# A hybrid decoder layer in fp32: sixteen buffers for the streamed weights, low halves on one engine, and a weaker wait before the decay factors

### What is the reference?

```python
h  = rms_norm(x, attn_norm_g)
z  = h @ w_in                     # 1024 x 2560: q, k, v of attention; r, k, v, w, a, g of RWKV
A  = sliding_window_attention(q, ka, va, sinks)            # 8 heads of 64, 2 of keys
R  = rwkv7_time_mix(...)          # per token: S = S*w + (S a) b^T + v k^T;  y = S r
x  = x + concat([A, R]) @ w_out                            # 1024 x 1024
x  = x + square(relu(rms_norm(x, mlp_norm_g) @ w_up)) @ w_down   # 1024 x 4096, 4096 x 1024
return rms_norm(x, final_norm_g)
```

### What was edited?

It has three parts, and a fourth that only renames.

1. All low halves of the 72 pieces are written by VectorE, at the place where it or GpSimd had them before. `on_pool` and GpSimd's `split_piece` are gone.
2. Seven more raw buffers (`EXTRA = 7`), for the pieces alone. They lie in SBUF where the recurrence has nothing: three where h of the first nine units was, four that are free once all units are projected. The buffers of the tail (h3, u and others) are laid out anew around them. `slot_of` gives a piece its buffer, `loads_before` counts the loads on it for the semaphore.
3. GpSimd's `pc` of tile t waits for one state less: for the first chunk of tile t-2 (`2 * t - 3`), no longer for both.
4. Semaphores of small steps in a row (rs_mean, rs_root, rs_diag and others) are merged into one that counts.

```diff
+EXTRA = 7
+SLOTS = [2, 3, 4, 5, 6, 7, 8, 9, 10, 11, 0, 1, 12, 13, 14, 15]
+
+def slot_of(q):
+
+    return q % RAW if q < N_IN else SLOTS[(q - N_IN) % len(SLOTS)]
...
-def on_pool(m):
-
-    return m % 3 == 2
...
             def load_w(q):
-                if q >= RAW:
+                s = slot_of(q)
+                if q >= N_IN + len(SLOTS):
+                    wait_low(sp, q - len(SLOTS))
+                elif s >= RAW:
+
+                    sp.wait_ge(proj_full, units_done(N_ALL if s < RAW + 3 else N_IN, 2))
+                elif q >= N_IN:
+                    wait_low(sp, s + RAW * ((N_IN - 1 - s) // RAW))
+                elif q >= RAW:
                     wait_low(sp, q - RAW)
...
-            for q in range(1, N_IN + RAW):
+            for q in range(1, N_IN + len(SLOTS)):
                 load_w(q)
...
                 b = t % 2
-                need("state", 2 * (t - 1))
+                need("state", 2 * t - 3)
                 TT_(pc[b][:, 0::CHUNKS], pe_[b][:, 0::CHUNKS], pm[b][:, 1::CHUNKS]).then_inc(done["pc"], 1)
...
             def split_piece(m):
 
-                if not on_pool(m):
-                    dve.wait_ge(w_hi_ok, m + 1)
-                    TT_(w_lo[m % RING][:], w_raw[(N_IN + m) % RAW][:], w_hi[m % RING][:].bitcast(F32), ALU.subtract)\
-                        .then_inc(low_v, 1)
+                dve.wait_ge(w_hi_ok, m + 1)
+                TT_(w_lo[m % RING][:], w_raw[slot_of(N_IN + m)][:], w_hi[m % RING][:].bitcast(F32), ALU.subtract)\
+                    .then_inc(low_v, 1)
```

### What does the profiler show before the change?

One profiled execution on the slowest core, in us unless ns is written; L12 is line 12 of the kernel. 1 busy time (PEld: TensorE's weight loads), 2 busy tenths in 40 slices (PEclk: granted clock), 3 DMA queues, 4 the chain that ended last, 5 costly groups with the idle time before them and its releaser, 6 DMA issues.

```text
span 520.6 us, 14461 instructions; the slowest of 8 cores (516.6 to 520.6 us)
## 1 busy us (share of the span) xinstructions
PE 468.6 (90%) x6096; PEld 403.1 (77%) x6096; DVE 360.7 (69%) x559; ACT 226.2 (43%) x401; POOL 240.2 (46%) x220
## 2 busy tenths in 40 slices
PE   3999999999998899999999999899996888889884
PEld 2777888888987788889898988688784677678753
DVE  2937344655976879677787877574547699988993
ACT  2770000102251435444445545237424578577752
POOL 4868842323574443554545353620113346456542
PEclk9999999999998999999999999899978799999998
DMA  8994141111631000000000000101205589999951
GB/s 230 250 251 160 42 121 42 41 42 40 196 129 42 3 4 3 4 3 4 4 3 5 3 4 4 42 4 42 89 34 166 172 274 323 327 328 302 342 192 40
DMA packets 16047, 56.01 MB, mean 108 GB/s; under 512 B 2160, under 2 KB 2160, under 8 KB 15984
## 3 DMA queue, kind: packets, MB, share of 16 engines
q1 hardware_dynamic: 15984, 55.09, 33.9%
HBM read 54.56 MB, written 0.52 MB: 106 GB/s over the span
## 4 chain that ended last, share of the span: by engine, by line
PE 61%; DVE 19%; issue 7%; POOL 6%; ACT 4%; DMA 2%; SPq 0%; POOLq 0%; DVEq 0%; ACTq 0%
PE bank L1390 18%; PE bank L1439 15%; DVE w_lo L1056 8%; PE bank L1395 4%; PE bank L1701 4%; PE bank L1704 3%; PE bank L1362 3%; PE bank L1698 3%; PE bank L1645 3%; DMA w_raw<-in_x 2%; POOL bt L839 2%; POOL aa L839 2%; DVE state L1183 2%; ACT w_hi L495 2%; PE bank L1658 1%
## 5 line engine op out<-in xcount | busy, mean ns | idle before, releaser
L1056 DVE TENSOR_TENSOR w_lo<-w_raw,w_hi 128x1024 fp32r<-128x1024 f32 x48 | 88.4, 1881 | 15.1 <-ACT w_hi L495 15.1
L839 POOL TENSOR_TENSOR w_lo<-w_raw,w_hi 128x1024 fp32r<-128x1024 f32 x24 | 63.0, 2626 | 67.6 <-ACT w_hi L495 67.6
L495 ACT ACTIVATE w_hi<-w_raw 128x1024 fp32r<-128x1024 f32 x72 | 75.3, 1059 | 26.9 <-PE bank L1704 24.8
L763 POOL TENSOR_TENSOR wu_lo<-w_raw,wu_hi 128x512 fp32r<-128x512 f32 (+1 forms) x20 | 44.4, 2222 | 56.7 <-ACT wu_hi L495 56.5
L495 ACT ACTIVATE wu_hi<-w_raw 128x1024 fp32r<-128x1024 f32 x20 | 21.0, 1056 | 92.7 <-PE bank L1390 68.7
L1390 PE MATMUL bank<-h_hi,wu_hi 128*128 128x512 f32 x144 | 47.5, 393 | 0.5 <-DVE h_lo L975 0.5
L1439 PE MATMUL bank<-X,LT 64*64 64x64 f32 (+1 forms) x1280 | 47.4, 220 | 0.6 <-DVE zkv L1018 0.5
L1390 PE MATMUL bank<-h_lo,wu_hi 128*128 128x512 f32 x144 | 47.0, 389 | 0.0
L1390 PE MATMUL bank<-h_hi,wu_lo 128*128 128x512 f32 x144 | 46.9, 389 | 0.0
L495 ACT ACTIVATE X<-bank 128x256 f32<-128x256 f32 x64 | 24.5, 384 | 51.7 <-PE bank L1439 49.1
L1439 PEld LDWEIGHTS bank<-X,LT 64*64 64x64 f32 x1280 | 42.1, 134 | 3.9 <-issue 0.8
(11 more groups left out here) (233 smaller groups left out, 1103.5 us busy)
## 6 DMA issues: line engine op xcount, KB each, us to landing
w_raw<-in_w_rest SPq DMA_DIRECT2D x72, 512.0 KB, 7.2
w_raw<-in_w_units SPq DMA_DIRECT2D x20, 512.0 KB, 5.6
w_raw<-in_x SPq DMA_DIRECT2D x8, 512.0 KB, 12.3
x<-in_x_own SPq DMA_DIRECT2D x1, 512.0 KB, 3.9
gf_s<-in_g_final SPq DMA_DIRECT2D x1, 512.0 KB, 9.4
out<-y_out SPq DMA_DIRECT2D x2, 256.0 KB, 2.4
w2a_s<-in_w2a SPq DMA_DIRECT2D x1, 256.0 KB, 13.5
g_s<-in_g SPq DMA_DIRECT2D x1, 256.0 KB, 15.3
```

The lines of the kernel that those rows point to most:

```text
L495: return nc.scalar.activation(o, i, f, **kw)
L763: G.tensor_tensor(flat(wu_lo[n % UNIT_RING][:])[:, c], w_raw[n % RAW][:, c], flat(wu_hi[n % UNIT_RING][:])[:, c].bitcast(F32), ALU.subtrac ...
L839: return G.tensor_tensor(o, a, b, op)
L1056: return V.tensor_tensor(o, a, b, op)
```

### What were the times without the change?

| | us |
|---|---|
| median of 3 runs | 522.7 |
| lowest and highest | 521.81, 524.56 |
| the profiled execution, whole | 522.28 |
| its slowest core's span (core 7) | 520.6 |
| spans of the eight cores | 516.6 to 520.6 |
| PE busy on core 7 | 468.6 (90%) |
| DVE busy | 360.7 (69%) |
| POOL busy | 240.2 (46%) |
| ACT busy | 226.2 (43%) |

### What did the forecast say?

TensorE was taken to set the end, except where it waits for a low half or a small step. Gains of 11.5 + 0 + 1.5 + 0.7 + 1.8 = 15.5 us, from the median of 522.7, gave 507.2, range 503.0 to 512.0.

### Did it help?

Faster: a run takes 2.8% less time than it did.

| us | before | after |
|---|---|---|
| whole executions | 521.59 to 524.56, median 522.7 (5) | 507.9 and 508.3 |
| ratio, 95% interval | | 0.9719, 0.9676 to 0.9762 |
| the profiled execution | 522.28 | 508.3 |
| its slowest core's span | 520.6 (core 7) | 506.6 (core 6) |
| spans of the eight cores | 516.6 to 520.6 | 502.8 to 506.6 |

I had predicted 507.2 and a range of 503 to 512. On another chip the same kernel gave 507.15 and 508.63 against 520.86 (ratio 0.9747, 0.9726 to 0.9769). Three more executions of the first series (519.9 to 559.3) are left out of all comparisons, since in them two or more cores ran at a lower clock than the others.

What follows compares the result with a forecast made beforehand.

Steps and rivals of the forecast that it cites:

- part 4: Decay factors in the recurrence: GpSimd's pc waits for one state less, so bt comes earlier; 1.8 us gained.
- Part 1: Streamed part: all low halves on VectorE end TensorE's waits for w_lo; 11.5 us gained.
- second rival: Streamed part: transfers writing SBUF, not GpSimd, make the long w_lo, so VectorE stays slow; 543 us, chance 0.04.
- Part 2: Streamed part: sixteen raw buffers keep transfers ahead of TensorE, with 10 us to spare; booked at 0.
- first rival: Streamed part: transfers become the bound once a piece costs over about 1.83 us; 512 us, chance 0.10.
- Part 3: Steps between recurrence and streamed part: yc ends 1.5 us earlier, pieces 9 and 10 end 0.7 earlier.
- 6 x 0.3: Recurrence, decay factors: six tiles where TensorE waited for bt, 0.3 us gained in each, 1.8 in sum.
- third rival: Recurrence and steps behind it: part 4 loses what its bound allows, part 3 gives half; 511.6 us, chance 0.10.
- fourth rival: TensorE's low clock between 377 and 412 us moves, most of one low stretch goes, up to 3 us; 504, chance 0.12.

Runs made afterwards that it cites:

- spread: Changed kernel with sixteen buffers, GpSimd writing every third low half again as before: 522.5 us, one execution, against 520.86.
- read: Changed kernel plus 21 useless 128x1024 GpSimd products that read two SBUF tensors, at every third streamed piece: 543.12 us, one execution.
- write: Changed kernel plus two 128x1024 GpSimd memsets, which read nothing, at every third streamed piece: 518.9 us.
- part 4 alone: Kernel before the change with only the weaker wait of GpSimd's pc (2 * t - 3): median 523.9 us against 521.98, ratio 1.0029.
- the chip of the 510 us: Second chip for the changed kernel with GpSimd's bt held behind VectorE's at in every tile: 510.28 to 511.99 us against 521.56, ratio 0.9797.
- the chip of the 500.64: First chip for the changed kernel with GpSimd's bt held behind VectorE's at in every tile: 500.64 and 507.46 us, ratio 0.9674.

### Why was the prediction right, and where it wasn't?

The total came out right, and one of its four parts, part 4, was wrong in sign; the others made up for it in part, which is luck.

**Part 1** held as a mechanism: no GpSimd w_lo, all of VectorE's under 1228 ns, no wait for w_lo. The three kernels on the lock (spread, read, write) leave the second rival, 543 by transfers, without ground: with transfers at 92% and no GpSimd read there is no long w_lo, and with GpSimd's reads there is. The size: I summed 87.9 for the pieces, 4.0 for u and 2.4 for the low clock at the start, 94.3. Three cores of the changed kernel and five of its rerun, which have the full clock in the streamed part and just ahead of it, need 91.8 (one of them 91.7): the sum without the last term, 91.9. The mean over all cores is 92.9. The mis-sized term is the low clock: I carried the 0.60 of the earlier trace rows over; after, the core in the profile has 0.72 in those 6 us, 1.7 us lost instead of 2.4, and those have lost none. Measured gain 13.1, booked 11.5.

**Part 2** was booked at 0 with sixteen buffers, and no core waited for a landing. That nobody waited for a landing before, with nine buffers, said nothing about a TensorE that takes a piece each 1.43 us: with nine the changed kernel loses 3.3. The first rival (transfers, 512) needed 1.83 us a piece. Here 22.64 MB in 75 us at 92.3% busy are 1.60 us of the queue's busy time a piece, and the run with a quarter more bytes, some 2.0 a piece, shows the rival come true: ScalarE waits for landings, and the stream is 3.7 us longer than the nearest kernel's on that chip.

**Part 3** was booked at 2.2 in two terms, measured at 2.9. yc by rstd takes 0.68 instead of 2.77:

```profile
391.26 2.36 DVE L1070 TENSOR_TENSOR w_lo<-w_raw,w_hi 128x1024 fp32r<-128x1024 f32 x2
393.54 0.68 DVE L1070 TENSOR_TENSOR yc<-yc,rstd 128x512 f32<-128x512 f32 x1
```

From the first `mu` to the transposes of this output are 8.2 us instead of 9.7 on the mean: the 1.5 that I worked out. The step behind it, to the turning of x2, shrank by 1.2 where I had 0.7. In part that is the clock: on the cores that have no stretch at the lower clock in it (four before, six after) it shrank by 1.0. The last 0.2 is between the turning and the first up piece, and I didn't take it apart.

**Part 4** is the step that failed. I gave it 1.8 earlier; the recurrence ends 3.2 later. "6 x 0.3" had two faults. In five tiles it was right in mechanism and a little low: kt 1.02, the wait for IYL 0.69 where I had written about 0.7, 0.4 per tile where I had 0.3. The sixth, the last tile, isn't of their kind. I had worked out the overlap from the tiles that I read the earlier trace rows, with bt as the last of GpSimd's products that meets kt and at, and taken it for all six; that the last tile has rt and the bonus product behind bt stands in the code. With them kt and at take 1.7 each, and TensorE's gap of 2.5 us is followed by a stretch at 1.2 GHz on all cores. Against one execution of the same kernel with the strong wait this costs 2.1, and with rt held back there is a gain of 2.0. What remains of the 3.2, the 1.1 us between the end of the recurrence with the strong wait (383.0) and that of the kernel before (381.9), isn't settled, and is no more than single executions differ by; five of the eight cores of the one have a stretch at the lower clock around 176 to 211 us, two of the other, which fits it but wasn't tested.

My bounds for part 4 were -1.5 and +3.9, and the measured -3.2 lies outside. It was made up by parts 1 and 3, with 2.3 us more than booked, and by the slowest core: mean spans fell by 13.0, the slowest by 14.0. So that the 507.2 came out near 508.3 is in part luck: one term was wrong in sign and others were too small. The third rival (part 4 loses what its bound allows, 511.6) was true in its first half. The fourth rival, that the low clock between 377 and 412 us moves, also happened, in the streamed part, with 1.4 us (2.4 lost by the sum, 1.0 by the mean over the cores) and not 3.

### What carries over to other kernels?

When a wait ahead of one engine's queue is weakened, write down all that is queued behind it in each iteration, the first and the last apart, and see what it will now run beside. For VectorE and GpSimd that means: in these runs a VectorE product of two SBUF tensors and a GpSimd product that reads SBUF didn't go on side by side, so a wait that keeps GpSimd off VectorE's few critical products can be a gain, though it looks like a delay. Buffers that bring nothing today can be what a faster consumer needs tomorrow: test them together with the other part, not only alone.

### What did the runs show of the hardware?

**A third clock value.** In the kernel with bt behind at, on its second chip, the granted clock in the streamed part was 0.81 of full speed for stretches of 15 to 27 us. Two windows of core 0 (columns as in the earlier trace rows), 408 to 433 and 484 to 496 us:

```profile
408.00:433.00 25.00, 25.00 (x105) 21.00 (x104) 21.93 (x22) 19.20 (x24) 0.00 (x0) 0.81 1.00 331
484.00:496.00 12.00, 12.00 (x53) 9.74 (x52) 9.27 (x8) 7.20 (x7) 0.00 (x0) 1.00 0.00 0
```

And matmuls with the low halves of pieces from 440 to 452 us, of core 0 at 0.81 and of core 5 at 1.00, in the same execution:

```profile
L1715 PE MATMUL bank<-w_lo,h_hi x10: 432/433/435, 440.4 to 446.9; 128*128 128x512 f32 x10
```
```profile
L1715 PE MATMUL bank<-w_lo,h_hi x9: 388/392/392, 439.7 to 445.2; 128*128 128x512 f32 x9
```

TensorE is busy throughout in both, so this isn't the low level that follows a gap. The stretches come in pairs of cores: cores 0 and 1 have the same ones, 2 and 3, 4 and 5, 6 and 7, but the pairs of a die have different ones. The stream is 6 us longer than in the execution without them. Both profiled executions of the changed kernel have no such stretch there; those with nine buffers and with part 4 alone have it, on cores 6 and 7 for nearly the whole stream. With nine buffers these two cores take 103.9 and 105.2 us where the other six take 96.2. With the weak wait alone they take 106.2 and 106.0, and the other six 105.8 to 106.4: there the low clock costs nothing, as TensorE waits for VectorE anyway. The whole kernel before says the same: 520.1 to 523.3 on the chip of the 510 us, at a mean granted clock of 0.93 to 0.98 by core, and 520.6 to 521.7 on the chip of the 500.64, at 0.97 to 0.98. So the clock was hidden before, and removing the waits made it visible; part of a gain can be lost to it on one chip and not on another.

The page "TensorE: Matmul & The Clock Gate" of the Trainium skill, Part 1, tells of a third value of 13/16 that a limit on the peak current sets for a whole die. The value agrees (13/16 is 0.8125); that it takes a die as one doesn't, since here it went by pairs.

**A gap's second price.** In the last tile of the recurrence a gap of 2.5 us was followed by a stretch at the lower level (1.2 GHz), here on core 6 of the changed kernel (columns as in the earlier trace rows):

```profile
331.20:334.60 3.40, 3.40 (x84) 3.00 (x80) 0.59 (x2) 1.35 (x4) 0.30 (x1) 0.51 0.02 5
```

It is on every core of all nine profiled executions that have this gap, on 3 of 16 cores with the strong wait, whose tiles have gaps of 0.4 and 0.65, and on none of 24 with rt or bt held back. For the gaps of 0.7 in the tiles ahead of it the runs don't agree: the changed kernel had one to three such stretches per core from 175 to 310 us in one execution and none to two in another, but with nine buffers or with part 4 alone, whose tiles have the same gaps, six and five of the eight cores had none; in the kernel before, six had none. With bt behind at, the tiles have a gap of 0.4, and there was none from 200 to 350 us in either execution. Which property of the gaps decides it wasn't tested.
